# Experts' blocks: gate, then the preceding block's down products, then up

### What does this kernel compute?

```python
def expert_block(args):
    xb, e = args
    gate = xb @ w_gate[e] + b_gate[e]
    up = xb @ w_up[e] + b_up[e]
    gate = jnp.minimum(gate, SWIGLU_LIMIT)
    up = jnp.clip(up, -SWIGLU_LIMIT, SWIGLU_LIMIT)
    glu = gate * jax.nn.sigmoid(SWIGLU_ALPHA * gate)
    return (glu * (up + 1.0)) @ w_down[e] + b_down[e]
```

### What does the change do?

TensorE's pass becomes gate of block i, the transposes, down of block i-1, up of block i. The queue that asks for the weights follows: gate, down, up.

```diff
     with sp.Fori(0, count) as i:
-        loads(i, "bei", "fresh", range(0, DOWN_FROM))
+        loads(i, "bei", "fresh", range(0, UP_FROM))
         loads(i, "bed", "freshd", range(DOWN_FROM, MOE_SLOTS))
+        loads(i, "bei", "fresh", range(UP_FROM, DOWN_FROM))
...
-    def gate_up(i, first=False):
+    def block(i, first=False):
...
         turn(b[7], m["xg"]).then_inc(*done(("xturned", None)))
-
         pe.wait_ge(*sg.event("uc", loop=i, back=1))
         bias(b[1], m["sel"][:], 1)
+
+        if not first:
+            pe.wait_ge(*sg.event("ycopy", loop=i, back=1))
+            pe.wait_ge(*sg.event("seld", loop=i, back=1))
+            bias(b[2], m["seld"][:], 2)
+            pe.wait_ge(*sg.event("hT", loop=i))
+            for c in range(DOWN_FROM, MOE_SLOTS):
+                pe.wait_ge(*sg.event("raw", c, loop=i))
+                products(c, b[2], m["hT"]).then_inc(*sg.inc("mo_down", also=[("used", c)] + [("seld_used", None)] * (c == DOWN_FROM) + [("y", None)] * (c == MOE_SLOTS - 1)))
+
         for c in range(UP_FROM, DOWN_FROM):
             pe.wait_ge(*sg.event("raw", c, loop=i))
             products(c, b[1], m["xT"]).then_inc(*done(("used", c), *[("u", None)] * (c == DOWN_FROM - 1)))

-    gate_up(0, True)
+    block(0, True)
     with pe.Fori(1, count) as i:
-        gate_up(i)
-
-        pe.wait_ge(*sg.event("ycopy", loop=i, back=1))
-        pe.wait_ge(*sg.event("seld", loop=i, back=1))
-        pe.wait_ge(*sg.event("hT", loop=i))
-        bias(b[2], m["seld"][:], 2)
-        for c in range(DOWN_FROM, MOE_SLOTS):
-            pe.wait_ge(*sg.event("raw", c, loop=i))
-            products(c, b[2], m["hT"]).then_inc(*sg.inc("mo_down", also=[("used", c)] + [("seld_used", None)] * (c == DOWN_FROM) + [("y", None)] * (c == MOE_SLOTS - 1)))
+        block(i)
```

### Where does the old version spend its time?

The page is one execution under the profiler, slowest core; times in us unless marked ns, Lnnn a source line. Parts: engine busy times, 40 slices in busy tenths (PEclk is TensorE's granted clock), DMA queues, the critical chain, the costliest instruction groups (busy, mean ns, idle before and its releaser), DMA issues.

```text
span 3006.6 us, 38039 instructions
## 1 busy us (share of the span) xinstructions
PE 2817.5 (94%) x13136; PEld 1709.1 (57%) x13136; DVE 1232.4 (41%) x2132; ACT 743.8 (25%) x1068; POOL 113.0 (4%) x171
## 2 busy tenths in 40 slices
PE   6899999999999999999999969999999999999993
PEld 5676678888777667888877743333333332332221
DVE  5884766765683554333485431111111111111113
ACT  4733442222463334222333310000000000000001
POOL 0000000000000003000020000000000000000002
PEclk8999999999999999999999979999999999999997
DMA  8271336764323036342223084959889899999995
GB/s 260 70 214 39 98 114 183 216 182 129 103 84 84 15 84 176 89 121 77 87 70 103 1 310 157 408 202 407 316 315 409 317 410 410 410 410 410 410 410 192
DMA packets 399230, 638.69 MB, mean 212 GB/s; under 512 B 34640, under 2 KB 284624, under 8 KB 399136
## 3 DMA queue, kind: packets, MB, share of 16 engines
q1 hardware_dynamic: 381024, 590.80, 54.8%
q0 software_dynamic: 9376, 31.14, 3.0%
q10 hardware_dynamic: 8736, 15.47, 1.5%
HBM read 610.79 MB, written 26.54 MB: 212 GB/s over the span
## 4 chain that ended last, share of the span: by engine, by line
PE 76%; DMA 7%; DVE 6%; ACT 4%; SPq 4%; issue 2%; POOL 0%; ACTq 0%; DVEq 0%; another core or an unknown queue 0%
PE bank L2496 26%; PE bank L194 14%; PE bank L196 13%; PE bank L195 13%; DMA ring<-w_down 5%; SPq L2388 3%; PE bank L2501 1%; PE bank L1112 1%; PE bank L1071 1%; PE bank L2490 1%; DVE WLO L167 1%; PE bank L1072 1%; ACT WHI L157 1%; DVE x2t L2598 1%; DMA ring<-w_up 1%
## 5 line engine op out<-in xcount | busy, mean ns | idle before, releaser
L2496 PE MATMUL bank<-ring,xT 128*64 128x512 f32 x3200 | 715.6, 595 | 17.0 <-DMA ring<-w_up 10.9
L194 PE MATMUL bank<-HH,WHI 128*128 128x512 f32 x1344 | 542.7, 404 | 24.2 <-DVE WLO L167 10.7
L196 PE MATMUL bank<-HH,WLO 128*128 128x512 f32 x1344 | 530.2, 395 | 0.0
L195 PE MATMUL bank<-HL,WHI 128*128 128x512 f32 x1344 | 530.1, 394 | 0.0
L2496 PEld LDWEIGHTS bank<-ring,xT 128*64 128x64 f32 x3200 | 220.8, 137 | 458.5 <-issue 378.8
L2496 PE MATMUL bank<-ring,hT 128*64 128x512 f32 x1600 | 367.7, 597 | 15.9 <-DMA ring<-w_down 14.2
L167 DVE TENSOR_TENSOR WLO<-RAW,WHI 128x2048 fp32r<-128x2048 f32 (+1 forms) x132 | 281.4, 2133 | 110.2 <-ACT WHI L157 110.0
L194 PEld LDWEIGHTS bank<-HH,WHI 128*128 128x128 f32 x1344 | 257.1, 191 | 86.0 <-issue 16.3
L195 PEld LDWEIGHTS bank<-HL,WHI 128*128 128x128 f32 x1344 | 257.0, 191 | 55.1 <-issue 2.9
L196 PEld LDWEIGHTS bank<-HH,WLO 128*128 128x128 f32 x1344 | 256.5, 191 | 55.3
L2461 DVE TENSOR_SCALAR gc<-bank 128x512 f32<-128x512 f32 x50 | 34.6, 691 | 592.3 <-PE bank L2496 582.7
(11 more groups left out here) (439 smaller groups left out, 2803.2 us busy)
## 6 DMA issues: line engine op xcount, KB each, us to landing
ring<-w_gate SPq DMA_DIRECT2D x256, 512.0 KB, 10.8
ring<-w_up SPq DMA_DIRECT2D x256, 512.0 KB, 13.9
ring<-w_down SPq DMA_DIRECT2D x256, 512.0 KB, 15.1
RAW<-w_ffn_in SPq DMA_DIRECT2D x88, 512.0 KB, 5.2
RAW<-w_ada SPq DMA_DIRECT2D x40, 1024.0 KB, 5.2
RAW<-w_in SPq DMA_DIRECT2D x37, 1024.0 KB, 6.1
RAW<-w_ffn_out SPq DMA_DIRECT2D x32, 704.0 KB, 4.8
expert_results<-ysb ACTq DMA_DIRECT2D x102, 128.0 KB, 5.5
```

What stands on the lines that cost most here:

```text
L194: pe.matmul(out, lhi, rhi, start=start, stop=False)
L195: pe.matmul(out, lhi, rlo, start=False, stop=False)
L196: return pe.matmul(out, llo, rhi, start=False, stop=stop)
L2496: ins = pe.matmul(out[halves(h), :], xT[:, k % 4, halves(k // 4)], m["ring"][:, c, h * 512:(h + 1) * 512], start=False, stop=k == KD - 1)
```

### How long did it take before?

| What | Value |
|---|---|
| median of three runs | 3008.13 us (3007.38 to 3011.65) |
| the profiled execution's own time | 3008.36 us |
| span in its trace | 3006.6 us |
| TensorE matmuls, busy | 2817.5 us, 94% |
| chain that ended last: TensorE | 76% |
| the same: DMA | 7% |
| matmuls of gate and up in the blocks, x3200 | 715.6 us busy, 17.0 us idle before them |
| matmuls of down in the blocks, x1600 | 367.7 us busy, 15.9 us idle before them |
| mean granted TensorE clock | 0.97 |

### What was predicted before the run?

The experts' blocks were taken to alternate between TensorE (22.4 us a block) and full DMA (24.1 us). TensorE-limited blocks add 72 less 8 us, full-DMA blocks 19: +83 us, giving 3091 us, range 3068 to 3112.

### Faster or slower?

Change in run time: +1.8%.

The changed kernel takes 3064.41 us (median of four runs, 3058.37 to 3065.32) against 3009.46 us for the kernel before beside it: a ratio of 1.0185, 95% interval 1.0173 to 1.0197. It is slower by 55 us. The profiled execution took 3065.32 us, and its trace spans 3063.6 us.

The account below looks back on a forecast made before the run.

Parts of the forecast that it names:

- The direction: Whole kernel: slower with chance 0.94, within 0.2% 0.03, faster 0.03.
- the mechanism: Experts' blocks: no work is removed; gate and down follow up and the transposes directly, so TensorE waits for other engines.
- the sum: Experts' blocks: 72 us less 8 us, plus 19 us, giving +83 us, all on the path.
- The gap: Each experts' block: about 1.87 us ahead of gate and 0.7 us ahead of down, together 2.6 us.
- The passes limited by TensorE: Some 28 of 50 blocks, at 22.4 us, pay the whole gap: 72 us, less 8 us of short DMA waits.
- The passes of full DMA: The 21 or so blocks at 24.1 us pay only the 0.9 us that passes the DMA's pace: 19 us.
- The rival: Full DMA, 500 us: gaps hidden, new order ends waits for weights, 7 us per 100; 2971 us; chance of faster 0.03.
- That the weights are asked for in the order of their use: Weight loads in the blocks: order of use is kept, so a full DMA moves the same bytes at the same rate.

### Why was the prediction wrong by its size?

The changed kernel is slower because TensorE now stands still twice in every pass of the loop: 1.8 us ahead of gate, until VectorE has written uc, xT and sel (the last two are gate's tokens and bias selector), and 0.5 to 0.6 us ahead of down, until ScalarE has written hT (the transposed hidden values that down multiplies). Before, the down products covered the first and the up products the second. The starts of gc, VectorE's first step behind gate, give the length of each pass, 48 from the second gc to the last. A pass that waits for no weights went from 22.405 to 24.78 us. Over 48 passes that is 114 us, of which the old kernel had spent 59 us waiting for weights anyway; 55 us are left. In a kernel of the new order with both waits taken away (it leaves out the later blocks' true tokens, and ScalarE writes hT ahead of th) the pass was 22.40 us again.

The direction and the mechanism were forecast. The step that failed is the sum: it came to 83 us and the measured difference is 55 us, which put 3064.41 us below the range's 3068. It took the gaps a little too long and, above all, the old kernel's waits for weights, which swallow a part of them, too short. Its terms, one by one:

- **The gap, forecast at 2.6 us a pass, is 2.375 us.** Both gaps were found where they were forecast, but the hand-over between engines was taken as 0.22 us each from the gc step of the kernel before. After sel (2165.23 plus 0.23) TensorE started 0.12 us later, at 2165.58, and after hT (2174.17 plus 0.58) 0.05 us later, at 2174.80. Over 48 passes the difference is about 11 us, a part of what the next two terms are off by.
- **The passes limited by TensorE: forecast 72 us less 8 us of their own waits for weights, measured 47 us.** In the first 27 passes the kernel before waited 17 us (622.07 - 27 x 22.405), not 8, so 27 x 2.375 = 64 us became 47. The stretch of 100 us from which the forecast took these passes, 2100 to 2200 us, falls between two long ones and shows no wait; the length of each pass has them all (23.90 us for the first, then 26.23, 26.32, 26.61 and 26.11 us every fifth or sixth pass).
- **The passes of full DMA: forecast 0.9 us for each of 21, 19 us; measured 8 us.** Their pace before was taken as 24.1 us, from the matmuls counted in 100 us; 21 passes took 512.39 us, 24.40 us each. From the fourth of them on their lengths repeat in fours (24.17, 28.25, 22.40 and 22.41 us, together 97.2 us, 24.31 us each). A count in a slice is good to a per cent only: the changed kernel's even passes of 24.78 us make 444 matmuls in 100 us, and its slices show 444 to 448. Four of the new passes are 99.1 us. That is longer than 97.2, so DMA no longer sets the pace; 410 GB/s x 97.2 / 99.1 = 402 GB/s is what the trace shows.
- **The end of the blocks was not in the sum.** Up is now the last product, and TensorE waits 3.0 us, once, for VectorE's hh behind it.
- **The rival, that the new order ends the waits for weights (2971 us): it did not.** They are gone because TensorE is slower. With 2.62 us of extra transposes a pass in the old order they went as well (48 passes in 1201 us, 25.02 us each). With both gaps taken out of the new order they came back, and were larger, 74.5 us against 59.0, at a time of 3023.97 us against 3005.93 us (ratio 1.0064, 1.0047 to 1.0081).
- **That the weights are asked for in the order of their use, "so a full DMA moves the same bytes at the same rate", did not cover everything.** Without the gaps the new order still took 15 us more over the 48 passes. Up's slots are freed a whole down later than gate's (up was asked for 15.0 us after gate, 7.3 us in the kernel before), and the trace then shows longer waits where the loads catch up. That the late request is their cause is argued, not shown. The gaps hide this cost, since at 24.78 us a pass nothing waits for weights; it is no part of the measured 55 us.

The Trainium skill's page "Perfetto Trace Analysis", section "Optimization Strategy", says to look for the gaps on the engine one works for and for the semaphore behind each. The trace agrees: 79.0 us of TensorE's waits are put to sel and 17.8 us to hT, where the kernel before had 1.6 us for sel, once, and none for this hT; taking those two away gave the old pass back.

### What carries over to other kernels?

In a loop that is software-pipelined over several engines, each block of products also covers the other engines' work between two dependent ones; before reordering, list for each pair that becomes adjacent what lies between them (here 1.8 us and 0.5 to 0.6 us a pass, which had been free). Look in the old trace for a place where the new neighbours already meet: here the second block's gate followed up directly, since the first block has no down before it, and waited 1.6 us for sel. Where some passes are bound by one engine and some by DMA, the sum is best taken pass by pass from the starts of one operation: time added to the engine is paid only where it passes the wait that was there, here 55 of 114 us. And waits that vanish from a slower kernel are no gain: adding the same delay to the old order made them vanish too.

### What did the runs show of the hardware?

DMA held 410 GB/s over about 500 us in the kernel before (2400 to 2900 us), with this one core at work; the weights alone were 72 slots of 512 KB in four passes of 97.2 us together, 388 GB/s. The Trainium skill's page "DMA: Bandwidth & Descriptors", section "Where 436 GB/s comes from", gives 435 GB/s as the ceiling of the ports and says that for transfers between memory and the core about 358 GB/s binds, half of what it gives for the memory stack that two cores share. With one core running the trace goes past the latter, and the measurement decides.

Transposes of 128x128 f32 in a row started 0.11 us apart (28 of them in 3.11 us, 2600.05 to 2603.16), in the old kernel with extra transposes, while their row gives 0.275 us as the mean duration of one: durations of pipelined matmuls overlap and must not be added up.

The part ahead of the blocks, the same in all kernels, differs by some 10 us between executions: the first gc started at 1785.6 us in the profile of the kernel before, and at 1775.7 us in that of the kernel with both gaps out, at mean granted clocks of 0.970 and 0.974 over the whole span. A comparison of single profiles by their spans would have taken that for the change.
